# Key-weight loads that order themselves behind an x tile without being counted as readers of its buffer

**Trace summary.** The page is one execution under the profiler, slowest core; times in us unless marked ns, Lnnn a source line. Parts: engine busy times, 40 slices in busy tenths (PEclk is TensorE's granted clock), DMA queues, the critical chain, the costliest instruction groups (busy, mean ns, idle before and its releaser), DMA issues.

```text
span 2088.8 us, 25775 instructions; the slowest of 8 cores (2074.9 to 2088.8 us)
## 1 busy us (share of the span) xinstructions
PE 1998.4 (96%) x10064; PEld 935.5 (45%) x10064; DVE 581.2 (28%) x903; ACT 472.7 (23%) x982; POOL 148.1 (7%) x173
## 2 busy tenths in 40 slices
PE   3999999999999999999799999999999999999896
PEld 2644444444444444444344444444444444444342
DVE  4745665533211222126301111100101011016416
ACT  3644544100111111025400001000000011014655
POOL 0001102000000000000000000000000000000233
PEclk9899999999999999999999999999999999999998
DMA  9650222734444443667663444444433453465354
GB/s 221 195 82 1 41 41 40 111 63 77 75 75 77 77 75 61 130 113 193 155 110 73 86 86 75 93 80 81 79 69 70 84 88 69 76 144 128 75 91 162
DMA packets 49796, 194.21 MB, mean 93 GB/s; under 512 B 3307, under 2 KB 4715, under 8 KB 43660
## 3 DMA queue, kind: packets, MB, share of 16 engines
q0 software_dynamic: 38688, 137.44, 39.5%
q1 hardware_dynamic: 10988, 55.13, 8.2%
HBM read 313.20 MB, written 16.78 MB: 158 GB/s over the span
## 4 chain that ended last, share of the span: by engine, by line
PE 90%; DMA 6%; DVE 2%; issue 1%; ACT 1%; POOL 0%; DVEq 0%; SPq 0%; ACTq 0%; POOLq 0%
PE bank L367 89%; DMA arena<-w_ffu 2%; DMA arena<-xp 1%; PE bank L375 1%; DMA arena<-w_k 1%; DMA arena<-w_ple 1%; DVE arena L358 1%; DVE arena L361 1%; DMA arena<-w_mix 1%; ACT arena L355 1%; DVE arena L525 0%; POOL arena L503 0%; DVE arena L784 0%; DVE arena L1042 0%; DVEq L147 0%
## 5 line engine op out<-in xcount | busy, mean ns | idle before, releaser
L367 PE MATMUL bank<-arena 128*128 128x512 bf16 (+3 forms) x9408 | 1963.4, 370 | 39.8 <-DMA arena<-w_ffu 11.7
L367 PEld LDWEIGHTS bank<-arena 128*128 128x128 bf16 (+1 forms) x9408 | 892.9, 98 | 1086.7 <-issue 80.3
L358 DVE TENSOR_TENSOR arena<-bank,arena 128x512 f32<-128x512 f32 (+4 forms) x432 | 313.6, 739 | 1374.0 <-PE bank L367 1154.3
L355 ACT ACTIVATE arena<-bank 128x512 f32<-128x512 f32 (+7 forms) x400 | 222.2, 563 | 1477.5 <-PE bank L367 1087.8
L355 ACT ACTIVATE arena<-arena 128x1 f32<-128x1 f32 (+4 forms) x393 | 215.4, 563 | 85.0 <-DMA arena<-xp 36.8
L361 DVE SCALAR_TENSOR_TENSOR arena<-arena 128x512 f32<-128x512 f32 (+3 forms) x73 | 88.8, 1221 | 7.1 <-ACT arena L355 2.2
L375 PE MATMUL bank<-arena 128*128 128x128 bf16 x656 | 51.7, 230 | 32.0 <-DVE arena L406 28.0
L343 POOL DMA_DIRECT2D arena<-w_ffu x44 | 31.4, 714 | 607.4 <-PE bank L367 371.8
L375 PEld LDWEIGHTS bank<-arena 128*128 128x128 bf16 x656 | 44.6, 104 | 47.4 <-issue 36.7
L1341 POOL TENSOR_TENSOR arena<-arena 128x512 f32<-128x512 f32 x31 | 46.1, 1488 | 91.8 <-DVE arena L358 44.7
L361 DVE SCALAR_TENSOR_TENSOR arena<-bank,arena 128x256 bf16<-128x256 f32 (+1 forms) x56 | 32.0, 571 | 48.3 <-ACT arena L355 25.1
(11 more groups left out here) (28 smaller groups left out, 72.7 us busy)
## 6 DMA issues: line engine op xcount, KB each, us to landing
arena<-w_ffu POOLq DMA_DIRECT2D x44, 1024.0 KB, 9.0
arena<-w_gate POOLq DMA_DIRECT2D x16, 1536.0 KB, 13.6
arena<-w_fd POOLq DMA_DIRECT2D x16, 1408.0 KB, 11.9
arena<-x SPq DMA_DIRECT2D x16, 1024.0 KB, 9.4
arena<-w_conv POOLq DMA_DIRECT2D x8, 1536.0 KB, 13.4
arena<-xp SPq DMA_DIRECT2D x8, 1024.0 KB, 13.7
arena<-w_mix POOLq DMA_DIRECT2D x4, 2048.0 KB, 16.5
x1s<-arena SPq DMA_DIRECT2D x8, 1024.0 KB, 11.3
```

The source lines that it names most:

```text
L355: P.emit("act", lambda e: e.activation(out=out, in_=in_, func=func, **kw), reads=reads, writes=writes, partw=partw)
L358: P.emit("dve", lambda e: e.tensor_tensor(out=out, in0=in0, in1=in1, op=op), reads=reads, writes=writes, partw=partw)
L367: P.emit("pe", lambda e, l=l, r=r, j=j: e.matmul(out_ap, lhsT=l, rhs=r, start=(start and j == 0), stop=(stop and j == n - 1)), reads=reads ...
```

**Starting point.**

- time, median of 3 runs: 2088.57 us (2087.22 to 2088.94)
- profiled execution, its time: 2090.4 us
- span of the profiled execution, slowest core (core 5): 2088.8 us
- spans of the eight cores: 2074.9 to 2088.8 us
- TensorE busy: 1998.4 us, 96%
- VectorE / ScalarE / GpSimd busy: 581.2 / 472.7 / 148.1 us
- the chain that ended last: PE 90%, DMA 6%, DVE 2%

**Computes.**

```python
# x: (4, 2048, 2048) f32
h = rms_norm(x, g_pre_mix)
a_x, a_b, a_c, q, k, v, og, a_lr, gate_a, gate_b = split(h @ w_in)
y_a = short_conv_branch(a_x, a_b, a_c, conv_w, w_a_out)
y_b = gla_branch(q, k, v, og, a_lr, ...)       # 4 heads, key width 128, value width 256
x = x + rms_norm((sigmoid(gate_a) * y_a + sigmoid(gate_b) * y_b) @ w_mix_out, ...)
x = x + rms_norm(swiglu(rms_norm(x, ...)), ...)
x = x + rms_norm(sigmoid(rms_norm(x, ...) @ w_ple_gate) * (p @ w_ple_proj), ...)
# inside gla_branch, per chunk of 64 frames:
z = a_lr @ w_alpha_up + b_alpha_up;  log_a = log_sigmoid(z) / 16
state = decay * state + (k * exp(b_last - b))^T v   # a recurrence over the whole sequence
```

**Change tried.** The helper that records a transfer gets a list `after`: the transfer waits for the writers of these buffers, as it does for `reads`, but it isn't entered as one of their readers. The four loads of the key weights name the buffer of the second x tile (n = 1) under `after` instead of `reads`. They are still issued only after that tile has arrived. The load of tile 5, which goes to the same buffer, no longer waits for them.

```diff
-    def dma(self, en, sem, fn, reads=(), writes=(), partw=()):
+    def dma(self, en, sem, fn, reads=(), writes=(), partw=(), after=()):
...
         reads, writes, partw = self._flat(reads), self._flat(writes), self._flat(partw)
-        waits = self._needs(E, reads, writes, partw)
+        waits = self._needs(E, reads + self._flat(after), writes, partw)
...
     for h in range(4):
         wkb.append(wk_r.buf(f"wk{h}"))
-        P.dma("pool", f"wf_wk{h}", lambda e, h=h: e.dma_start(...), reads=[xin[1][1]], writes=[wkb[h]])
+        P.dma("pool", f"wf_wk{h}", lambda e, h=h: e.dma_start(...), after=[xin[1][1]], writes=[wkb[h]])
```

More of the change, by code:

```diff
@@ L502, in build_program @@
         wkb.append(wk_r.buf(f"wk{h}"))
-        P.dma("pool", f"wf_wk{h}", lambda e, h=h: e.dma_start(out=wk_r.ap[:, h * 2048:(h + 1) * 2048], in_=w_k[h], max_dma_last_dim=8192), reads=[xin[1][1]], writes=[wkb[h]])
+        P.dma("pool", f"wf_wk{h}", lambda e, h=h: e.dma_start(out=wk_r.ap[:, h * 2048:(h + 1) * 2048], in_=w_k[h], max_dma_last_dim=8192), after=[xin[1][1]], writes=[wkb[h]])
         if h == 0:
```

**Effect.** Run time stayed within half a per cent, down by 0.39%.

The changed kernel took 2082.47 us (median of 20 runs, 2078.52 at the fastest), the kernel before 2088.88 us beside it. The ratio is 0.9961, with a 95% interval of 0.9954 to 0.9969; unlike the two medians it leaves out the executions disturbed by a lower clock on one die, six of 20 after and three of 20 before. That is a gain of 0.39%, or 0.0039 x 2088.9 = 8.1 us. The profiled execution took 2079.9 us; its slowest core is core 4, with a span of 2078.4 us (core 5 and 2088.8 us before).

The account below looks back on a forecast made before the run. The prediction took the order in which the loads arrive as the bound. Gate products starting 10 us earlier, carried to the end, gave 2088.6 - 10 = 2078.6; it predicted 2078 us, range 2071 to 2086, with the clock only in the spread.

Parts of the forecast that it names:

- what pays: In the load stretch, the value weights, which nothing reads there, give way to the early tiles; no byte goes away.
- Tiles 5, 6 and 7 are issued some 15 to 20 us earlier and share the engines with the key weights: SyncE's queue: tiles 5, 6, 7 issued at about 17, 21 and 24.5 us, estimated at 34, 41 and 48 us.
- The key blocks take twice their time alone: Key-weight transfers beside the early tiles: blocks 1, 2, 3 at double their time alone, at 33, 39 and 45 us.
- The gate products start 10 us earlier, at 48 to 49 us: TensorE: third key block starts at 39 us, about 8 us of work follow, gate products at 48 to 49 instead of 58.84.
- The clock only widens the range: TensorE's granted clock, 40 to 60 us: staying high adds some 5 us; falling anyway loses about 5 of the 10.
- All of it reaches the end: TensorE does the later work in the same order, so the 10 us go through to the end: 2078.6 us.
- The way to a slower kernel, tiles crowding out the key weights by 12 us more than reckoned: Third and fourth key blocks come 12 us later than reckoned, TensorE waits: about 2091 us; slower had chance 0.06.

**Why the prediction was right.**

The prediction said about 2078 us, 10 us faster. Measured were 8.1 us by the ratio 0.9961 (0.9954 to 0.9969), and 9.1 us at a point 530 us into the program.

The main cause of the gain is that the x tiles 5 to 7 are loaded ahead of, and no longer against, 2 MB of value weights (as written, in bf16) that nothing reads until later. The prediction named this: what pays, it said, is the value weights. In the kernel before, tile 5 was issued only when all four key blocks had landed, at 36.6 us, and by then the value weights were next on the other queue and shared the transfer engines with the tiles. With that hold kept and the value weights alone moved behind tile 7, the program had gained 8.7 us at 530 us, and the ratio to the kernel before was 0.9948 (0.9933 to 0.9962): nearly the whole gain, without releasing the tiles. With the change, moving the value weights as well added nothing (that point came at 528.8 against 528.7 us).

Point by point:

- **Tiles 5, 6 and 7 are issued some 15 to 20 us earlier and share the engines with the key weights.** Right: they were issued at 16.2 to 23.5 us instead of 36.6 to 38.0. Tile 5 was forecast for 34 us and was used at 28.45 on the profiled core, tile 6 for 41 and used at 34.30: the tiles got a larger share than reckoned, and the key blocks a smaller one.
- **The key blocks take twice their time alone.** Right in kind, too small in size. Block 1 was forecast for 33 us and reached TensorE at 34.84 (35.6 in the mean of the cores); block 2 for 39 and came at 41.63 (42.1). Between the two lie 6.8 us, against 3.15 us in the kernel before with no tile in flight, and between blocks 0 and 1 9.5 us, with several tiles in flight. The Trainium skill says, in "DMA: Bandwidth & Descriptors", section "Issuing engines are not separate DMA queues", that transfers from all issuing engines run on the same 16 engines and interleave. The trace agrees: tiles from SyncE's queue stretched GpSimd's key blocks from 3.15 to 6.8 us.
- **The gate products start 10 us earlier, at 48 to 49 us.** This term was mis-sized: the mean over the cores moved from 57.9 to 51.5 us, 6.3 us. Block 2 came 3.1 us later than reckoned in the mean, and the forecast counted from the slowest core's 58.84 us, 1.0 above the mean. The work from the start of block 2 to the gate products was reckoned at 9 to 10 us and took 9.0 on six cores. On the other two, the profiled one among them, it took 10.7, because block 2 still ran at the low clock behind the waits for key blocks (2.86 and 3.40 us instead of 1.91).
- **The clock only widens the range.** This was the other mis-sized term, and it made up for the first: the prediction gave some 5 us to a clock that stays high, as a chance outside its sum, and 2.7 us came. In 40 to 60 us the granted clock was 0.68 before (0.57 to 0.71 over the eight cores), a mean of the levels 1.2 and 2.4 GHz, after TensorE had idled 10.3 us and then 4.6 us again for tiles; with the change it was 0.91 (0.91 to 1.00), as TensorE ran without a gap from 41.6 us. The first group of gate products, 20 matmuls with half a key block, fell from 7.28 to 3.83 us. From the start of this group to the point at 530 us the cores took 479.9 us in the mean before and 477.2 with the change. Two more kernels show that this is the clock and not the arrival of the tiles. With the transfers of the kernel before, and only TensorE's gaps filled with matmuls, the granted clock was 0.96 to 1.00 in that stretch and the same way took 477.3 us. "TensorE: Matmul & The Clock Gate" of the Trainium skill, section "What's actually happening", says that throttled is the default and activity releases it; the run with filled gaps agrees, 1.00 in place of 0.68 on the slowest core with the transfers where they were. With tiles held for two key blocks, so that the gate products started as early as with the change (51.8 us) but at the low clock, the way took 480.0 us and 6.0 us were gained. So the 9.1 us are 6.3 of earlier start and 2.7 of clock, up to rounding.
- **All of it reaches the end.** Nearly, as far as can be told: 9.1 us at 530 us were 8.2 us at 940 us, at ScalarE's third table load, and 8.2 us at its last, near 2030 us. The cores of one execution scatter by about 5 us at the third load and about 14 us at the last, so the 0.9 us between is not clear of that scatter.
- **The way to a slower kernel, tiles crowding out the key weights by 12 us more than reckoned.** It is the right mechanism: TensorE's waits before blocks 1 and 2 are now 7.9 us on the profiled core. But the delay beyond the forecast was 3 us and not 12.

So the forecast of the whole came out nearer than its parts, and that much was luck: 3.7 us too much for the earlier start, 2.7 us left out for the clock.

**What to carry to other kernels.**

When a load waits for another engine's transfers, look at what the transfer engines do from the end of that wait on: a prefetch that nothing reads yet may be what delays the load, and delaying the prefetch gave as much here as ending the wait. Releasing loads early moves the wait to whatever they then overtake, so follow the next consumer in order. And where a change closes a gap of TensorE, count the slow matmuls behind the gap as a term of the sum, from their durations at either level, and not as spread.

**What the runs showed of the hardware.**

- A gap of TensorE was paid twice: once as idle time, and again in the work behind it. Twenty matmuls took 7.28 us behind gaps of 4 to 10 us, and 3.83 us where TensorE had been at work; over the 480 us behind the gap this came to 2.7 us. Filling the gaps with matmuls whose results nobody reads made the kernel 0.12% faster (interval 0.01 to 0.22%).
- Starting earlier and starting warm came to the same: with the hold kept and the value weights late, the gate products started at 49.1 us at the low clock, with the change at 51.5 us at the full clock, and at 530 us the two were 0.3 us apart.
